# A shift product and a later transpose for the small expert of each pair, in a decoder trunk whose expert weights stream

## Chip, cores and metric

One core of a Trainium2 chip runs the whole program in one launch. The metric is the device time in microseconds (us).

## The reference, cut to what matters

Two decoder layers on 256 tokens of width 1024. The second layer ends in eight SwiGLU experts of width 3584, of which each token uses two:

```python
def swiglu(h, w_gate, w_up, w_down):
    a = jnp.einsum('bsd,df->bsf', h, w_gate)
    b = jnp.einsum('bsd,df->bsf', h, w_up)
    return jnp.einsum('bsf,fd->bsd', jax.nn.silu(a) * b, w_down)
...
for e in range(N_EXPERTS):
    y = y + combine[..., e:e + 1].astype(h.dtype) * swiglu(h, w_gate[e], w_up[e], w_down[e])
```

The change lies in this part alone.

## The kernel before

**Units.** The weights of the experts come as 336 units of 1 MB (128 x 2048 numbers). A unit has the same way each time. SyncE issues its load into one of 6 buffers `raw`, as soon as the buffer's last unit is through. ScalarE rounds it into one of 4 buffers `whi` (L548). VectorE writes the rest of the rounding into one of 3 buffers `wlo` (L921); that frees the `raw` buffer. TensorE multiplies by both parts. Each of the two instructions on a unit is called a cut here; ScalarE and VectorE do the cuts in the order of the units, between their other work, and all engines work through a list in program order.

**Pairs and steps.** Experts are taken in 4 pairs, each a large one (up to 128 tokens) and a small one (up to 64). A pair has 7 steps of 512 hidden columns and 84 units, numbered 0 to 83 here; 0' is unit 0 of the next pair. In a step TensorE does, two units each: up sums of the large expert (`B_UA`), up sums of the small one (`B_UB`), gate sums of the large one (`B_GA`), gate sums of the small one (`B_GB`), then the down products of the step before, large and small. The first step of a pair has no down products, so it has units 0 to 7; step 1 has 8 to 19, and so on; 80 to 83 are the last down products. Between two pairs TensorE gathers the tokens of the next pair (`gather`, 32 products with a selection matrix, into the banks of `B_UA`, `B_UB`, `B_GA`, `B_GB` in turn), then scatters the results of the last one, and turns the selection matrix (`put_turned`).

**The large expert** is simple: ScalarE takes silu of the gate bank (`large_silu`), VectorE multiplies by the up bank, TensorE turns the product (`large_t`, 4 transposes), ScalarE rounds it into `thi` (`large_thi`), VectorE writes the rest into `tlo` (`large_tlo`).

**The small expert** has rows to spare. The high and the low part of its 64 tokens stand side by side as one operand of 128 columns, so one product with `whi` gives both (L1873), the low part's in the bank's lower 64 rows; a second product with `wlo` goes to the upper 64 rows (L1874). The sum is upper rows plus lower rows, which lie on other partitions. The kernel before adds them while turning. ScalarE copies both banks out (`sums_of`, L810). TensorE, in `fold` at the end of the step, turns the up sums (L1915, 4 transposes) and multiplies the gate sums by a matrix of two identities (L1919), which turns and adds at once. VectorE adds the turned halves (`small_up`, L1379), ScalarE takes silu (L815), VectorE multiplies (`small_mul`, L1385), ScalarE rounds (`small_thi`, L820) and VectorE writes the rest (`small_tlo`, L1391), all four on 128 x 256 turned numbers, in the step after.

Of the kernel before, what the change touches and what calls it, by code (L numbers as in the profile page):

```python
# [28 lines left out]
P = 128  # L29
# [5 lines left out]
FCH = 512  # L35
# [130 lines left out]
def trunk(nc, x, mem, rel_bias_table, mem_norm, norm_mix, norm_ffn, final_norm, swa_w_in, swa_sinks,  # L166
# [16 lines left out]
    with ctx:  # L183
# [39 lines left out]
        with ExitStack() as glu:  # L223
# [10 lines left out]
            small_h = sb("small_h", [P, 2, FT * HALF], scope=glu)  # L234
            put = sb("put", [P, 2, SEQ], F32R, scope=glu)
            gate = sb("gate", [P, 2], scope=glu)
            both_halves = sb("both_halves", [P, HALF], scope=glu)
# [49 lines left out]
        halves_set, sums_out, folded = sem("halves_set"), sem("sums_out"), sem("folded")  # L287
        up_turned, up_added = sem("up_turned"), sem("up_added")
        silu_b, act_b, thi_b, tlo_b = sem("silu_b"), sem("act_b"), sem("thi_b"), sem("tlo_b")
# [71 lines left out]
        def small_folded(part):  # L361

            return ps[:, B_GB, (1 - part) * FT * HALF:(2 - part) * FT * HALF]

        def turned_half(bank, half):

            return ps[:, bank, :].rearrange("p (k t) -> p k t", k=FT)[:, :, half * HALF:(half + 1) * HALF]

        def turned_both(bank):

            return ps[:, bank, :].rearrange("p (k two t) -> p k t two", k=FT, two=2)

        def small_act():

            return small_h[:, 1, :].rearrange("p (k t) -> p k t", k=FT)

        def small_sums(part):

            return (act_h, silu)[part][:, 1, :].rearrange("p (k t) -> p k t", k=FT)
# [156 lines left out]
        def _(act):  # L536
# [270 lines left out]
            def sums_of(part, unit):  # L807

                act.wait_ge(units_done, unit)
                act.activation(small_sums(part), four((B_UB, B_GB)[part]), ACT.Copy).then_inc(sums_out, 1)  # L810

            def small_silu(pair, s):

                act.wait_ge(folded, STEPS * pair + s + 1)
                act.activation(small_h[:, 0, :], small_folded(1), ACT.Silu).then_inc(silu_b, 1)  # L815

            def small_thi(pair, s):

                act.wait_ge(act_b, STEPS * pair + s + 1)
                act.activation(small_t(0), small_act(), ACT.Copy).then_inc(thi_b, 1)  # L820

            def experts(pair, first=False, final=False):
# [18 lines left out]
                sums_of(0, pair_unit(pair, 5))  # L841
                cut(MOE0 + 9, r)
                sums_of(1, pair_unit(pair, 7))
                put_out(pair)
                with act.Fori(1, STEPS) as s:
                    c, rs = MOE0 - 4, r + 2 * s
                    unit = pair_unit(pair, 12 * s - 4)
                    cut(c + 2, rs)
                    small_silu(pair, s - 1)
                    for i in range(3, 5):  # L850
                        cut(c + i, rs)
                    small_thi(pair, s - 1)
                    for i in range(5, 7):
                        cut(c + i, rs)
                    sums_of(0, unit + 3)
# [5 lines left out]
                    sums_of(1, unit + 7)  # L861
# [5 lines left out]
                small_silu(pair, STEPS - 1)  # L867
                if final:
                    small_thi(pair, STEPS - 1)
                    cut(MOE0 + PAIR_UNITS - 1, r)  # L870
                else:
                    cut(MOE0 + PAIR_UNITS - 1, r)
                    small_thi(pair, STEPS - 1)
                    cut(MOE0 + PAIR_UNITS, r)
# [30 lines left out]
        def _(dve):  # L905
# [333 lines left out]
            dve.tensor_tensor(both_halves[:, :], ident[:, 0:HALF], ident[:, HALF:P], ALU.add).then_inc(halves_set, 1)  # L1239
# [136 lines left out]
            def small_up(pair, s):  # L1376

                dve.wait_ge(up_turned, STEPS * pair + s + 1)
                dve.tensor_reduce(small_act(), turned_both(B_UB), mybir.AxisListType.X, ALU.add).then_inc(up_added, 1)  # L1379

            def small_mul(pair, s):

                dve.wait_ge(silu_b, STEPS * pair + s + 1)
                dve.wait_ge(up_added, STEPS * pair + s + 1)
                dve.tensor_tensor(small_h[:, 1, :], small_h[:, 1, :], small_h[:, 0, :], ALU.mult)\  # L1385
                    .then_inc(act_b, 1)

            def small_tlo(pair, s):

                dve.wait_ge(thi_b, STEPS * pair + s + 1)  # L1390
                dve.tensor_tensor(small_t(1), small_act(), small_t(0).bitcast(F32), ALU.subtract).then_inc(tlo_b, 1)  # L1391

            def experts(pair, first=False, final=False):
# [17 lines left out]
                with dve.Fori(1, STEPS) as s:  # L1411
# [10 lines left out]
                    for i in range(5, 9):  # L1422
# [9 lines left out]
                small_up(pair, STEPS - 1)  # L1432
                if final:
                    small_mul(pair, STEPS - 1)
                    cut(MOE0 + PAIR_UNITS - 2, r)
                    small_tlo(pair, STEPS - 1)
                    cut(MOE0 + PAIR_UNITS - 1, r)
                else:
                    cut(MOE0 + PAIR_UNITS - 2, r)
                    small_mul(pair, STEPS - 1)  # L1440
                    cut(MOE0 + PAIR_UNITS - 1, r)
                    small_tlo(pair, STEPS - 1)
                    cut(MOE0 + PAIR_UNITS, r)
# [32 lines left out]
        def _(pe):  # L1476
# [434 lines left out]
            def fold(pair, s):  # L1911

                pe.wait_ge(sums_out, 2 * (STEPS * pair + s) + 1)
                for j in range(FT):
                    last = pe.transpose(ps[:, B_UB, j * P:(j + 1) * P], small_sums(0)[:, j, :], ident)  # L1915
                last.then_inc(up_turned, 1)
                pe.wait_ge(sums_out, 2 * (STEPS * pair + s) + 2)
                for j in range(FT):
                    last = pe.matmul(small_folded(1)[:, j * HALF:(j + 1) * HALF], small_sums(1)[:, j, :],  # L1919
                                     both_halves[:, :], start=True, stop=True)  # L1920
                last.then_inc(folded, 1)
# [12 lines left out]
            def experts(pair, first=False, final=False):  # L1934
# [12 lines left out]
                for i in range(2):  # L1947
                    small_in(MOE0 + 6 + i, r, B_GB, i)
# [3 lines left out]
                fold(pair, 0)  # L1952

                def step(s, begin=False):
# [3 lines left out]
                    pe.wait_ge(up_added, STEPS * pair + s)  # L1958
# [5 lines left out]
                    pe.wait_ge(act_b, STEPS * pair + s)  # L1964
# [7 lines left out]
                    pe.wait_ge(tlo_b, STEPS * pair + s)  # L1972
                    for i in range(2):
                        small_out(c + 10 + i, rs, i, begin=begin)
                    fold(pair, s)
# [5 lines left out]
                for i in range(2):  # L1981
                    large_out(MOE0 + PAIR_UNITS - 4 + i, r, i, True)
                if not final:
                    gather(pair + 1)
# [9 lines left out]
            pe.wait_ge(halves_set, 1)  # L1994
# [36 lines left out]
```

## Time and profile before

| | |
|---|---|
| time, median of 3 runs | 1361.1 us (1360.14 to 1362.15) |
| the profiled execution | 1362.48 us, of which its span is 1360.7 us |
| busy share of the span | TensorE 98%, VectorE 83%, ScalarE 71% |
| DMA | 433.26 MB, mean 318 GB/s; 422 GB/s in most steps of the experts |
| granted TensorE clock | 0.998 of full speed over the span |

Durations in the rows are of one execution. A matmul's duration reaches into the next one's; what one costs in a row of many is the distance from start to start. The same goes for short instructions on VectorE and ScalarE.

### The profile page before, as it was taken

The numbers are of one execution on the slowest core, as the hardware profiler recorded it, in microseconds if no ns is written. First come the engines' busy times: TensorE is split into PE (matmuls) and PEld (weight loads), VectorE is DVE, ScalarE is ACT, GpSimd is POOL, SyncE is SP. The second block draws the span as 40 slices with busy tenths as digits, with TensorE's granted clock in tenths as the row PEclk, the third lists the DMA queues.
The fourth block names the chain that finished last, engine by engine and source line by source line (L and its number), as shares of the span: only waits on it lengthen the run. The fifth ranks groups of instructions, "written<-read, shape, count | busy, mean of one in ns | idle before, by whom it ended". The sixth has DMA issues, their size and how long they took to land.

```text
span 1360.7 us, 18862 instructions
## 1 busy us (share of the span) xinstructions
PE 1338.6 (98%) x6489; PEld 1068.8 (79%) x6489; DVE 1130.1 (83%) x998; ACT 966.0 (71%) x904; POOL 13.7 (1%) x26
## 2 busy tenths in 40 slices
PE   9999999999999999999999999999999999999997
PEld 7877888888787787777777777777777778777775
DVE  6576544444655789999999999999999999999998
ACT  6554533333454478888888888888888887888886
POOL 1100000000000000000000000000000000000000
PEclk9999999999999999999999999999999999999999
DMA  9813555555351049999999999999999999999994
GB/s 377 315 69 118 209 188 188 191 188 194 130 218 61 18 190 413 421 422 422 422 409 359 419 422 421 423 421 371 405 422 422 422 422 396 385 421 422 421 423 178
DMA packets 61401, 433.26 MB, mean 318 GB/s; under 512 B 7066, under 2 KB 7241, under 8 KB 10032
## 3 DMA queue, kind: packets, MB, share of 16 engines
q1 hardware_dynamic: 59312, 426.80, 77.6%
q0 software_dynamic: 1888, 5.78, 1.3%
q8 instruction: 26, 0.43, 0.1%
q10 hardware_dynamic: 160, 0.14, 0.0%
q14 instruction: 15, 0.12, 0.0%
HBM read 431.60 MB, written 1.09 MB: 318 GB/s over the span
## 4 chain that ended last, share of the span: by engine, by line
PE 89%; DVE 5%; DMA 2%; issue 2%; ACT 2%; DVEq 0%; ACTq 0%; SPq 0%
PE ps L1478 19%; PE ps L1479 19%; PE ps L1480 19%; PE ps L1874 6%; PE ps L1873 6%; PE ps L1888 3%; PE ps L1889 3%; DVE wlo L921 3%; PE ps L1919 2%; DMA raw<-in_moe_down 1%; PE ps L1807 1%; PE ps L1576 1%; PE ps L1603 1%; PE ps L1485 1%; PE ps L1915 1%
## 5 line engine op out<-in xcount | busy, mean ns | idle before, releaser
L921 DVE TENSOR_TENSOR wlo<-raw,whi 128x2048 fp32r<-128x2048 f32 (+1 forms) x403 | 908.9, 2283 | 101.9 <-PE ps L1480 63.8
L548 ACT ACTIVATE whi<-raw 128x2048 fp32r<-128x2048 f32 (+1 forms) x403 | 765.3, 1915 | 118.9 <-PE ps L1480 44.2
L1478 PE MATMUL ps<-whi,xhi 128*128 128x512 f32 (+1 forms) x880 | 346.6, 394 | 6.1 <-DVE wlo L921 2.6
L1479 PE MATMUL ps<-wlo,xhi 128*128 128x512 f32 (+1 forms) x880 | 342.2, 389 | 0.0
L1480 PE MATMUL ps<-whi,xlo 128*128 128x512 f32 (+1 forms) x880 | 342.0, 389 | 0.0
L1478 PEld LDWEIGHTS ps<-whi,xhi 128*128 128x128 f32 x880 | 165.2, 188 | 45.7 <-DVE wlo L921 7.3
L1480 PEld LDWEIGHTS ps<-whi,xlo 128*128 128x128 f32 x880 | 165.2, 188 | 34.3
L1479 PEld LDWEIGHTS ps<-wlo,xhi 128*128 128x128 f32 x880 | 165.3, 188 | 32.4
L1874 PE MATMUL ps<-wlo,xhi 128*64 128x512 f32 x392 | 155.2, 396 | 0.0
L1873 PE MATMUL ps<-whi,xhi 128*128 128x512 f32 x392 | 153.6, 392 | 0.0
L1478 PE MATMUL ps<-whi,thi 128*128 128x512 f32 x320 | 127.1, 397 | 0.1
L1480 PE MATMUL ps<-whi,tlo 128*128 128x512 f32 x320 | 124.9, 390 | 0.0
L1479 PE MATMUL ps<-wlo,thi 128*128 128x512 f32 x320 | 124.9, 390 | 0.0
L1873 PEld LDWEIGHTS ps<-whi,xhi 128*128 128x128 f32 x392 | 73.6, 188 | 34.3 <-DVE wlo L921 0.8
L1888 PE MATMUL ps<-wlo,thi 128*64 128x512 f32 x216 | 86.4, 400 | 0.1
L1889 PE MATMUL ps<-whi,thi 128*128 128x512 f32 x216 | 84.8, 392 | 0.0
L1478 PEld LDWEIGHTS ps<-whi,thi 128*128 128x128 f32 x320 | 60.0, 188 | 17.3 <-DVE wlo L921 5.2
L1480 PEld LDWEIGHTS ps<-whi,tlo 128*128 128x128 f32 x320 | 60.1, 188 | 13.0
L1479 PEld LDWEIGHTS ps<-wlo,thi 128*128 128x128 f32 x320 | 60.1, 188 | 11.7
L1874 PEld LDWEIGHTS ps<-wlo,xhi 128*64 128x64 f32 x392 | 52.7, 134 | 17.4
L1889 PEld LDWEIGHTS ps<-whi,thi 128*128 128x128 f32 x216 | 40.6, 188 | 18.5
L643 ACT ACTIVATE silu<-ps,stats 128x512 f32<-128x512 f32 x14 | 9.7, 690 | 57.0 <-PE ps L1480 57.0
(251 smaller groups left out, 1078.1 us busy)
## 6 DMA issues: line engine op xcount, KB each, us to landing
raw<-in_moe_up SPq DMA_DIRECT2D x112, 1024.0 KB, 9.3
raw<-in_moe_gate SPq DMA_DIRECT2D x112, 1024.0 KB, 9.8
raw<-in_moe_down SPq DMA_DIRECT2D x112, 1024.0 KB, 9.6
raw<-in_ffn_up SPq DMA_DIRECT2D x14, 1024.0 KB, 4.8
raw<-in_ffn_gate SPq DMA_DIRECT2D x14, 1024.0 KB, 4.8
raw<-in_ffn_down SPq DMA_DIRECT2D x14, 1024.0 KB, 4.8
raw<-in_dil_w_in SPq DMA_DIRECT2D x10, 1024.0 KB, 4.7
raw<-in_swa_w_in SPq DMA_DIRECT2D x4, 1024.0 KB, 19.5
```

The source lines that it names most:

```text
L548: act.activation(whi[:, c % HIS, 0:span(c)], raw[:, c % RAW, 0:span(c)], ACT.Copy).then_inc(hi_ready, 1)
L921: dve.tensor_tensor(wlo[:, c % LOS, 0:n], raw[:, c % RAW, 0:n], whi[:, c % HIS, 0:n].bitcast(F32), ALU.subtract).then_inc(lo_ready, 1)
L1478: pe.matmul(dst, ahi, bhi, start=start, stop=False)
L1479: pe.matmul(dst, ahi, blo, start=False, stop=False)
L1480: return pe.matmul(dst, alo, bhi, start=False, stop=stop)
L1485: pe.matmul(ps[:, bank, 0:SEQ], ident, mats[:, 0:SEQ], start=True, stop=True)
L1576: last = pe.matmul(dst, qk[half, pair % 2, qb * P:(qb + 1) * P], qk[half, pair % 2, SEQ:SEQ + nk], start=True, stop=True)
L1873: pe.matmul(ps[:, bank, :], both, hi, start=kt == 0, stop=False)
L1874: last = pe.matmul(ps[0:HALF, bank, :], own, lo, start=False, stop=False)
L1888: pe.matmul(ps[0:HALF, B_Y[1][b], :], thi[:, ft, P:P + HALF], wlo[:, c % LOS, cols], start=False, stop=False)
L1889: return pe.matmul(ps[:, B_Y[1][b], :], thi[:, ft, P:2 * P], whi[:, c % HIS, cols], start=False, stop=stop)
L1919: last = pe.matmul(small_folded(1)[:, j * HALF:(j + 1) * HALF], small_sums(1)[:, j, :], both_halves[:, :], start=True, stop=True)
```

## The change

`small_up` and both products of the old `fold` go. ScalarE copies each bank of sums into one tile `low_sums` in the rounded 32-bit format. TensorE then multiplies it by `lower` (128 x 64, the identity's right half), which shifts the lower 64 rows up, and adds the result to the upper rows of the same bank: one product per bank. The two no longer stand together at the step's end: the up bank's comes after the large gate units, the gate bank's between the two large down units. ScalarE takes silu over the whole bank, VectorE multiplies 128 x 512 from PSUM, and TensorE turns the finished activation (`small_turn`, 4 transposes) after the second unit of the next step; ScalarE and VectorE then round out of PSUM. ScalarE's silu moves from behind the third cut of the next step to the end of its own step, its rounding from two cuts later to three; VectorE's `small_tlo` moves one cut later in a step, and at a pair's end from before the cut of unit 0' to behind it.

```diff
 # ScalarE
-                act.activation(small_sums(part), four((B_UB, B_GB)[part]), ACT.Copy).then_inc(sums_out, 1)
+                act.activation(low_sums[:, :], ps[:, (B_UB, B_GB)[part], :], ACT.Copy).then_inc(low_out, 1)
...
-                act.activation(small_h[:, 0, :], small_folded(1), ACT.Silu).then_inc(silu_b, 1)
+                act.activation(silu[:, 1, :], ps[:, B_GB, :], ACT.Silu).then_inc(silu_b, 1)
...
-                act.wait_ge(act_b, STEPS * pair + s + 1)
-                act.activation(small_t(0), small_act(), ACT.Copy).then_inc(thi_b, 1)
+                act.wait_ge(turned_b, STEPS * pair + s + 1)
+                act.activation(small_t(0), small_turned(), ACT.Copy).then_inc(thi_b, 1)
...
                 put_out(pair)
+                small_silu(pair, 0)
                 with act.Fori(1, STEPS) as s:
...
-                    cut(c + 2, rs)
-                    small_silu(pair, s - 1)
-                    for i in range(3, 5):
+                    for i in range(2, 6):
                         cut(c + i, rs)
                     small_thi(pair, s - 1)
...
                     cut(c + 13, rs)
+                    small_silu(pair, s)
 # VectorE
-                dve.tensor_tensor(small_h[:, 1, :], small_h[:, 1, :], small_h[:, 0, :], ALU.mult)\
+                dve.tensor_tensor(act_h[:, 1, :], ps[:, B_UB, :], silu[:, 1, :], ALU.mult)\
...
-                dve.tensor_tensor(small_t(1), small_act(), small_t(0).bitcast(F32), ALU.subtract).then_inc(tlo_b, 1)
+                dve.tensor_tensor(small_t(1), small_turned(), small_t(0).bitcast(F32), ALU.subtract).then_inc(tlo_b, 1)
...
                     cut(c + 1, rs)
-                    small_up(pair, s - 1)
-                    cut(c + 2, rs)
                     small_mul(pair, s - 1)
-                    for i in range(3, 5):
+                    for i in range(2, 6):
                         cut(c + i, rs)
                     small_tlo(pair, s - 1)
 # TensorE, gather
-                    if kt == 1 and not first:
-                        pe.wait_ge(up_added, STEPS * pair)
                     if kt == KT - 3 and not first:
-                        pe.wait_ge(act_b, STEPS * pair)
+                        pe.wait_ge(tlo_b, STEPS * pair)
 # TensorE
+            def fold(pair, s, part):
+                pe.wait_ge(low_out, 2 * (STEPS * pair + s) + part + 1)
+                last = pe.matmul(ps[0:HALF, (B_UB, B_GB)[part], :], lower[:, :], low_sums[:, :], start=False, stop=True,
+                                 skip_group_check=True)
...
+            def small_turn(pair, s):
+                pe.wait_ge(act_b, STEPS * pair + s + 1)
                 for j in range(FT):
+                    last = pe.transpose(ps[:, B_GB, j * P:(j + 1) * P], act_h[:, 1, j * P:(j + 1) * P], ident)
+                last.then_inc(turned_b, 1)
...
-                for i in range(2):
-                    small_in(MOE0 + 6 + i, r, B_GB, i)
+                small_in(MOE0 + 6, r, B_GB, 0)
+                fold(pair, 0, 0)
+                small_in(MOE0 + 7, r, B_GB, 1)
...
                 put_turned(pair)
-                fold(pair, 0)
+                fold(pair, 0, 1)
...
-                    pe.wait_ge(up_added, STEPS * pair + s)
+                    small_turn(pair, s - 1)
...
-                    pe.wait_ge(act_b, STEPS * pair + s)
+                    fold(pair, s, 0)
+                    pe.wait_ge(tlo_b, STEPS * pair + s)
...
-                    for i in range(2):
-                        large_out(c + 8 + i, rs, i, begin=begin)
+                    large_out(c + 8, rs, 0, begin=begin)
+                    fold(pair, s, 1)
+                    large_out(c + 9, rs, 1, begin=begin)
```

Three places of the program's order bear on what follows. First TensorE at the end of a pair that is not the last, from the last product of unit 81 over the gather to unit 82; before:

```order
L1480 MATMUL ps<-whi,tlo 128x512
L1807 MATMUL ps<-pick,nhi 128x256 [waits pick_ready]
...
L1807 MATMUL ps<-pick,nhi 128x256 [waits up_added]
...
L1807 MATMUL ps<-pick,nhi 128x256 [waits act_b]
...
L1888 MATMUL ps<-wlo,thi 64x512 [waits lo_ready,tlo_b]
```

The same place in the change (other line numbers, since lines went):

```order
L1448 MATMUL ps<-whi,tlo 128x512
L1889 MATMUL ps<-mats,act_h 128x128 [waits act_b]
L1889 MATMUL ps<-mats,act_h 128x128 x3
L1775 MATMUL ps<-pick,nhi 128x256 [waits pick_ready]
...
L1775 MATMUL ps<-pick,nhi 128x256 [waits tlo_b]
...
L1854 MATMUL ps<-wlo,thi 64x512 [waits lo_ready,tlo_b]
```

The transposes now stand ahead of the gather, and after 24 of the gather's 32 products TensorE waits for `tlo_b`, the small expert's last instruction on VectorE, where it waited for `act_b`, the multiplication.

Second, VectorE at the same place, from the cut of unit 80 to the first piece of the gathered tokens; before:

```order
L921 TENSOR_TENSOR wlo<-raw,whi 128x2048 [waits units_done,hi_ready]
L1373 TENSOR_TENSOR tlo<-ps,thi 128x4x128 [waits thi_a]
L921 TENSOR_TENSOR wlo<-raw,whi 128x2048 [waits units_done,hi_ready]
L1379 TENSOR_REDUCE small_h<-ps 128x256 [waits up_turned]
L921 TENSOR_TENSOR wlo<-raw,whi 128x2048 [waits units_done,hi_ready]
L1385 TENSOR_TENSOR small_h<-small_h 128x256 [waits up_added,silu_b]
L921 TENSOR_TENSOR wlo<-raw,whi 128x2048 [waits units_done,hi_ready]
L1391 TENSOR_TENSOR thi<-small_h,thi 128x4x64 [waits thi_b]
L921 TENSOR_TENSOR wlo<-raw,whi 128x2048 [waits units_done,hi_ready]
L1344 TENSOR_TENSOR xlo<-ps,xhi 128x2x128 [waits gxhi]
```

In the change:

```order
L901 TENSOR_TENSOR wlo<-raw,whi 128x2048 [waits units_done,hi_ready]
L1353 TENSOR_TENSOR tlo<-ps,thi 128x4x128 [waits thi_a]
L901 TENSOR_TENSOR wlo<-raw,whi 128x2048 [waits units_done,hi_ready]
L1359 TENSOR_TENSOR act_h<-ps,silu 128x512 [waits silu_b]
L901 TENSOR_TENSOR wlo<-raw,whi 128x2048 [waits units_done,hi_ready] x3
L1365 TENSOR_TENSOR thi<-ps,thi 128x4x64 [waits thi_b]
L1324 TENSOR_TENSOR xlo<-ps,xhi 128x2x128 [waits gxhi]
```

The rest of the small expert's rounding (`thi<-...`, which gives `tlo_b`) stands behind three cuts and not between the last two.

Third, ScalarE at the start of a pair, from the copy of the first step's gate sums to the cut of unit 10; before:

```order
L810 ACTIVATE silu<-ps 128x512 [waits units_done]
L787 ACTIVATE put<-ps 128x512 [waits put_done]
L788 ACTIVATE gate<-ps 128x2
...
L548 ACTIVATE whi<-raw 128x2048 [waits units_done]
L815 ACTIVATE small_h<-ps 128x256 [waits folded]
```

In the change:

```order
L793 ACTIVATE low_sums<-ps 128x512 [waits units_done]
L770 ACTIVATE put<-ps 128x512 [waits put_done]
L771 ACTIVATE gate<-ps 128x2
L798 ACTIVATE silu<-ps 128x512 [waits folded]
...
L531 ACTIVATE whi<-raw 128x2048 [waits units_done]
```

The silu now stands ahead of that cut, and waits for a product that TensorE does behind the one that `put` waits for.

## Rows read from the trace of the kernel before

**Rows 1.** Stretches: start:end, length, busy us per engine, clock, DMA share, GB/s.

```profile
634.86:664.70 29.84, 29.84 (x138) 22.74 (x137) 29.23 (x18) 25.54 (x19) 0.00 (x0) 1.00 1.01 422
...
694.95:731.40 36.45, 36.35 (x180) 28.88 (x179) 36.16 (x35) 28.52 (x25) 0.00 (x0) 1.00 0.95 376
731.40:761.32 29.92, 29.92 (x147) 23.80 (x146) 28.98 (x19) 26.13 (x22) 0.00 (x0) 1.00 0.98 388
...
1033.99:1063.24 29.25, 29.25 (x137) 22.97 (x136) 29.00 (x19) 25.06 (x19) 0.00 (x0) 1.00 1.01 422
```

**Rows 2.** DMA issues, KB each, us to landing; then landing of issues from 715 to 730.

```profile
raw<-in_moe_up SPq DMA_DIRECT2D x112, 1024.0 KB, 9.3
...
raw<-in_ffn_up SPq DMA_DIRECT2D x14, 1024.0 KB, 4.8
...
DMA to landing us min/median/max: 5.6/6.2/6.9
```

**Rows 3.** Timeline of ScalarE in a step: start, us, instruction, [idle before it, releaser].

```profile
605.75 1.92 ACT L548 ACTIVATE whi<-raw 128x2048 fp32r<-128x2048 f32 x1 [0.57 <-DMA raw<-in_moe_up]
...
627.46 0.57 ACT L810 ACTIVATE silu<-ps 128x512 f32<-128x512 f32 x1
```

**Rows 4.** Timeline of TensorE in that step.

```profile
604.93 0.60 PE L1915 MATMUL ps<-mats,act_h 128*128 128x128 f32 x4
605.36 1.00 PE L1919 MATMUL ps<-both_halves,silu 128*128 128x64 f32 x8
606.18 0.48 PE L1478 MATMUL ps<-whi,xhi 128*128 128x512 f32 x1
...
627.81 0.45 PE L1478 MATMUL ps<-whi,thi 128*128 128x512 f32 x1
...
630.64 0.60 PE L1927 MATMUL ps<-mats,act_h 128*128 128x128 f32 x4
630.99 0.48 PE L1888 MATMUL ps<-wlo,thi 128*64 128x512 f32 x1
```

**Rows 5.** Timeline of VectorE: one row of a step, then the first pair's end.

```profile
624.82 0.68 DVE L1368 TENSOR_TENSOR act_h<-ps,silu 128x512 f32<-128x512 f32 x1
...
695.55 2.28 DVE L921 TENSOR_TENSOR wlo<-raw,whi 128x2048 fp32r<-128x2048 f32 x1
697.75 0.69 DVE L1379 TENSOR_REDUCE small_h<-ps 128x256 f32<-128x512 f32 x1
698.35 2.28 DVE L921 TENSOR_TENSOR wlo<-raw,whi 128x2048 fp32r<-128x2048 f32 x1
700.55 0.42 DVE L1385 TENSOR_TENSOR small_h<-small_h 128x256 f32<-128x256 f32 x1
700.88 2.29 DVE L921 TENSOR_TENSOR wlo<-raw,whi 128x2048 fp32r<-128x2048 f32 x1
...
703.42 2.29 DVE L921 TENSOR_TENSOR wlo<-raw,whi 128x2048 fp32r<-128x2048 f32 x1
705.62 0.42 DVE L1344 TENSOR_TENSOR xlo<-ps,xhi 128x256 fp32r<-128x256 f32 x1
...
735.82 2.29 DVE L921 TENSOR_TENSOR wlo<-raw,whi 128x2048 fp32r<-128x2048 f32 x1 [0.94 <-ACT whi L548]
```

**Rows 6.** Timeline of TensorE at the first pair's end.

```profile
701.26 0.28 PE L1807 MATMUL ps<-pick,nhi 128*128 128x256 f32 x1
...
705.09 0.40 PE L1888 MATMUL ps<-wlo,thi 128*64 128x512 f32 x1
```

**Rows 7.** Timeline of ScalarE from there to the second pair's cut of unit 10.

```profile
707.40 3.72 ACT L548 ACTIVATE whi<-raw 128x2048 fp32r<-128x2048 f32 x2
...
733.23 0.60 ACT L787 ACTIVATE put<-ps 128x512 fp32r<-128x512 f32 x1 [0.63 <-PE ps L1825]
733.72 0.17 ACT L788 ACTIVATE gate<-ps 128x2 f32<-128x2 f32 x1
733.77 1.92 ACT L548 ACTIVATE whi<-raw 128x2048 fp32r<-128x2048 f32 x1
```

More of the change, by code:

```diff
@@ L359, in small_t, with small_turned @@
             return thi[:, :, P + HALF * part:P + HALF * (part + 1)]
[L361 to L379, printed above, removed]
+        def small_turned():
+            return ps[:, B_GB, :].rearrange("p (k t) -> p k t", k=FT)[:, :, 0:HALF]
         def pair_unit(pair, i):
@@ L847, in experts @@
                     unit = pair_unit(pair, 12 * s - 4)
-                    cut(c + 2, rs)
-                    small_silu(pair, s - 1)
-                    for i in range(3, 5):
+                    for i in range(2, 6):
                         cut(c + i, rs)
                     small_thi(pair, s - 1)
-                    for i in range(5, 7):
-                        cut(c + i, rs)
-                    sums_of(0, unit + 3)
+                    cut(c + 6, rs)
+                    low_sums_of(0, unit + 3)
                     for i in range(7, 9):
@@ L860, in experts @@
                         cut(c + i, rs)
-                    sums_of(1, unit + 7)
+                    low_sums_of(1, unit + 7)
                     for i in range(11, 13):
@@ L865, in experts @@
                     cut(c + 13, rs)
+                    small_silu(pair, s)
                 cut(MOE0 + PAIR_UNITS - 2, r)
-                small_silu(pair, STEPS - 1)
                 if final:
                     small_thi(pair, STEPS - 1)
-                    cut(MOE0 + PAIR_UNITS - 1, r)
-                else:
-                    cut(MOE0 + PAIR_UNITS - 1, r)
+                cut(MOE0 + PAIR_UNITS - 1, r)
+                if not final:
+                    cut(MOE0 + PAIR_UNITS, r)
                     small_thi(pair, STEPS - 1)
-                    cut(MOE0 + PAIR_UNITS, r)
                     gather_hi(pair + 1)
@@ L1431, in experts @@
                 cut(MOE0 + PAIR_UNITS - 3, r)
-                small_up(pair, STEPS - 1)
+                small_mul(pair, STEPS - 1)
+                cut(MOE0 + PAIR_UNITS - 2, r)
                 if final:
-                    small_mul(pair, STEPS - 1)
-                    cut(MOE0 + PAIR_UNITS - 2, r)
                     small_tlo(pair, STEPS - 1)
[L1437 to L1441, printed above, removed]
+                cut(MOE0 + PAIR_UNITS - 1, r)
+                if not final:
+                    cut(MOE0 + PAIR_UNITS, r)
                     small_tlo(pair, STEPS - 1)
-                    cut(MOE0 + PAIR_UNITS, r)
                     gather_lo(pair + 1)
@@ L1909, in small_out_by_halves @@
                             last.then_inc(y_half, 1)
-            def fold(pair, s):
-                pe.wait_ge(sums_out, 2 * (STEPS * pair + s) + 1)
-                for j in range(FT):
[L1915 to L1921, printed above, removed]
+            def fold(pair, s, part):
+                pe.wait_ge(low_out, 2 * (STEPS * pair + s) + part + 1)
+                last = pe.matmul(ps[0:HALF, (B_UB, B_GB)[part], :], lower[:, :], low_sums[:, :], start=False, stop=True,
+                                 skip_group_check=True)
+                if part == 1:
+                    last.then_inc(folded, 1)
+            def small_turn(pair, s):
+                pe.wait_ge(act_b, STEPS * pair + s + 1)
+                for j in range(FT):
+                    last = pe.transpose(ps[:, B_GB, j * P:(j + 1) * P], act_h[:, 1, j * P:(j + 1) * P], ident)
+                last.then_inc(turned_b, 1)
             def large_t(pair, s):
@@ L1980, in experts @@
                 pe.wait_ge(tlo_a, STEPS * pair + STEPS)
-                for i in range(2):
-                    large_out(MOE0 + PAIR_UNITS - 4 + i, r, i, True)
+                large_out(MOE0 + PAIR_UNITS - 4, r, 0, True)
+                if final:
+                    small_turn(pair, STEPS - 1)
+                large_out(MOE0 + PAIR_UNITS - 3, r, 1, True)
                 if not final:
+                    small_turn(pair, STEPS - 1)
                     gather(pair + 1)
```

27 lines of the change are left out of this document (10 added, 17 removed).

## Prediction

> **What bounds the kernel now.** I read the stretches by step first. A middle step takes 29.84 us, with TensorE busy all the time, VectorE 29.23 us, and DMA at 422 GB/s [rows 1]. All three look like the bound, so the next views must tell them apart. A step loads 12 units of 1.0486 MB; at 422 GB/s that is 29.82 us, the step's own length. A load lands 9.3 us after its issue here, and 4.8 us where the engines are less busy, in the dense part [rows 2]: at 2.486 us a unit, nearly four loads are on their way at any time, so DMA never lacks work. And ScalarE's cut waits 0.57 us for its load [rows 3]. So a middle step is bound by DMA; VectorE and TensorE are a few tenths short of it.
>
> At a pair's end this breaks. The step from 694.95 takes 36.45 us at 376 GB/s and the next one 29.92 at 388 [rows 1]. DMA loses 36.45 x 46/422 + 29.92 x 34/422 = 6.4 us there. The reader is to see why: loads wait for `raw` buffers, VectorE's cut frees these, and over the two steps VectorE falls 36.45 + 29.92 - 2 x 29.83 = 6.7 us behind a bound-by-DMA pace. Nearly all of its lateness, 6.4 of 6.7, becomes lost DMA time. After that DMA runs at its rate until the next pair's end and gives nothing back. So of the experts' time only what moves the cuts around the three pair ends (and the start and the tail) counts.
>
> **The change in a middle step.** TensorE: the old `fold` took 606.18 - 604.93 = 1.25 us [rows 4]. New are two products of 512 columns, at 0.23 us each (twelve of that kind from 627.81 to 630.64), and four transposes, 0.35 us as for the large expert (630.64 to 630.99): 0.81. It saves 0.44 us. VectorE: the reduction goes, 0.60 us from start to start (697.75 to 698.35); the product grows from 128 x 256, 0.33 us (700.55 to 700.88), to 128 x 512 out of PSUM, a 0.68 us instruction like the reduction's 0.69, so 0.60; `small_tlo` keeps its 256 columns [rows 5]. It saves 0.33 us. ScalarE: silu grows to 512 columns, 0.49 us (733.23 to 733.72) [rows 7]; it fits into the 0.57 us in which ScalarE waits for its load. The two copies stay. All this I cost at 0, since DMA covers it; if the cover were gone, VectorE's 0.33 x 28 = 9.2 us would be the gain.
>
> One new wait falls here: the second product needs ScalarE's copy of the gate sums, which runs from 627.46 to about 628.04, while TensorE would be there at 627.81 [rows 3, 4]. Some 0.25 us, with the second large down unit queued behind it: less than the 0.44 saved. Also 0.
>
> `small_tlo` now reads PSUM where it read SBUF. The rows have both: 0.42 us for 256 columns out of SBUF (700.55) and 0.42 us out of PSUM (705.62) [rows 5], so I change nothing. The Trainium skill ("VectorE: DVE Perf Modes", section "The TRN2 errata") gives a VectorE instruction 62 cycles more out of PSUM than out of SBUF, an estimate of 0.06 us each; by it the sum below would be 0.2 us higher.
>
> **The change at a pair's end**, by the clock of the first one. VectorE cuts unit 81 from 695.55 to 697.75 [rows 5]. Then, new: product to 698.35, three cuts of 2.2 us to 704.95, `small_tlo` 0.42: `tlo_b` at 705.37. ScalarE's share of it (transposes at 701.26 + 0.35, then 0.4 us of rounding, about 702.4) is ready long before.
>
> TensorE: before, the gather ran from 701.26 to 705.09, 32 products without a stall [rows 6]. Now the four transposes come first, 701.61; 24 products are done at 701.61 + 24/32 x 3.83 = 704.48; there it waits until about 705.42, 0.94 us; the last 8 end at 706.38. That is **1.29 us late**, not hidden: ScalarE copies the last gathered tokens, then makes the results' high part, and only then cuts unit 1' at 707.40 [rows 7], which VectorE and TensorE wait for. Late next are the cuts of 1' to 9', the scatter and the turning of the selection matrix, all in one chain.
>
> ScalarE then reads that turned matrix at 733.23 [rows 7]. Ahead of it TensorE now has one product more, 0.23: 734.75. The put and gate copies take 0.54, to 735.29; then silu, 0.49, stands ahead of the cut of unit 10'. It starts at 735.8 instead of 733.77, **2.0 us late**. VectorE was already waiting 0.94 us for this cut (735.82) [rows 5], so it passes on in full. Behind it VectorE gains: 0.33 for the product, now done in the wait, and 0.33 for `small_tlo`, until that comes a cut later. Cuts 11' to 16' are 1.3 to 1.7 us late.
>
> So `raw` buffers are freed 1.3 to 2.0 us later through the whole stretch in which DMA lacks loads. Loads with fewer others on their way land sooner, in 5.6 to 6.9 us instead of 9.3 [rows 2], and swallow some. The bounds are 0.7 us (half of the cuts' lateness) and 2.0 (all of the latest cut's). I take 1.5, near the upper one, because 6.4 of 6.7 us passed on before.
>
> **Start and tail.** The first pair has no wait in its gather. I take 0 there. In the last pair the transposes stand between the large down units and the last cuts follow the last load: 0 as well, with 0.1 us either way.
>
> **Sum.** Three pair ends x 1.5 = +4.5 us, bounds +2.1 and +6.0. The profiled execution's 1362.48 us (span 1360.7 and 1.8 around it) would become 1367.0. It is 1.4 above the runs' median, so against that median I forecast 1361.1 + 4.5 = **1365.6 us**, 1363.2 to 1367.1 by the bounds.
>
> **The rivals.** 0.2% is 2.7 us, about what a measurement of this kernel can tell from no change.
>
> *The loads swallow it.* If DMA has loads enough left in the stretch, or the wait in the gather is short because VectorE reaches `small_tlo` earlier than I work out, 0 to 0.5 us is lost per end: 1361 to 1362.5. For it: landing times have 3 us to give. Against it: 6.4 of 6.7.
>
> *Faster.* VectorE's 0.33 us a step reaches DMA where VectorE and not DMA paces: at the pair ends (two such steps each, 3 x 0.66 = 2.0 us) and in steps like the one from 1033.99, 29.25 us [rows 1], under DMA's pace (some four of these, 1.3 us). That gives 1361.1 - 3.3 = 1357.8. It decides if `tlo_b` comes before 704.5, so 0.9 us sooner than my sum has it, and the silu is not what the cut of 10' waits for. The order of cuts speaks against both.
>
> *Much slower.* The new product between the large down units waits for ScalarE in every step. My 0.25 us is covered; if ScalarE's copy came 1 us later, TensorE would lose some 0.5 us in each of 24 steps: 1373. Against it: ScalarE has 0.57 us of idle time a cut.
>
> **How the numbers follow.** Chances: forecast 0.50, swallowed 0.22, faster 0.18, much slower 0.10. Within 0.2% (1358.4 to 1363.8): 0.07 of the forecast, 0.20 of the swallowed, 0.04 of the faster case, 0.31. Faster: 0.14. Slower: 0.43 + 0.02 + 0.10 = 0.55. The range 1359.0 to 1369.0 leaves out about 0.10 below and 0.08 above; the forecast's own is 1363.2 to 1367.1.
>
> **What would show it.** In the changed profile: middle steps of 29.8 us at 422 GB/s; a stall of about 0.9 us in the gather behind its 24th product, ended by VectorE; at the second pair's start silu between the gate copy and the cut of unit 10', and that cut some 2 us later after the pair's end than before; the steps around pair ends at fewer GB/s. I am wrong if the gather has no stall, if DMA's rate there is not lower, or if middle steps leave 29.8 us either way.

## The result, and the profile after

The changed kernel takes **1365.08 us** (median of 20 runs, 1363.35 to 1369.0) where the kernel before takes 1362.02 (20 runs, 1360.14 to 1366.09). The ratio is 1.0024, with a 95% interval of 1.0018 to 1.0031: 3.06 us slower. I had forecast +4.5 us and 1365.6. The profiled execution took 1364.82 us, with a span of 1363.0.

The page shows none of it: the busy shares are those of before within a per cent.

```profile
PE 1334.0 (98%) x6321; PEld 1050.3 (77%) x6321; DVE 1123.1 (82%) x970; ACT 971.4 (71%) x904; POOL 13.7 (1%) x26
```

The stretches do. These are of the changed kernel, cut at the same instruction as [rows 1] (`large_tlo` of each step), with the same columns; a middle step, the first pair end, and the next two steps:

```profile
633.62:663.47 29.85, 29.59 (x132) 22.15 (x131) 29.00 (x18) 25.75 (x19) 0.00 (x0) 1.00 1.01 422
...
693.70:731.57 37.87, 36.48 (x176) 28.58 (x176) 36.03 (x34) 28.65 (x25) 0.00 (x0) 1.00 0.93 372
731.57:761.89 30.32, 30.32 (x143) 23.41 (x142) 28.73 (x18) 26.17 (x22) 0.00 (x0) 1.00 0.96 383
761.89:790.44 28.55, 28.55 (x131) 22.13 (x129) 28.55 (x18) 25.15 (x18) 0.00 (x0) 1.00 1.01 421
```

and, of the kernel before, the one of these stretches that stood in no row of mine:

```profile
761.32:790.21 28.89, 28.89 (x136) 22.69 (x135) 28.89 (x18) 24.90 (x18) 0.00 (x0) 1.00 1.02 422
```

The middle step is what it was: 29.85 us at 422 GB/s against 29.84 [rows 1]. The stretch over the pair end grows from 36.45 to 37.87 us and falls from 376 to 372 GB/s, the next one grows from 29.92 to 30.32 and falls from 388 to 383. The third goes the other way: 28.89 to 28.55 us. In both kernels VectorE is busy for the whole of it, but DMA runs at its rate there too, at 422 and 421 GB/s. The other two pair ends are alike: 36.06 + 29.92 + 28.90 became 37.32 + 30.32 + 28.55, and 36.55 + 29.92 + 28.90 became 37.30 + 30.32 + 28.55. The stretches of the three ends lengthen by 1.48, 1.31 and 0.80 us, 3.6 in all.

A longer stretch is not yet lost time, since DMA can load in it. Reckoned as in the prediction, as length times the shortfall from 422 GB/s, DMA loses time in the first two stretches of an end alone: 6.4, 5.5 and 5.1 us before, 7.3, 6.8 and 6.3 us now, 3.5 us more in all. (The second end had 382 and 393 GB/s and has 376 and 384, the third had 394 and 385 and has 383 and 382.)

Where they lose it, at the first one. TensorE in the gather, with its 24th and 25th product and the first one behind it (answers to [rows 6]):

```profile
703.20 0.28 PE L1775 MATMUL ps<-pick,nlo 128*128 128x256 f32 x1
704.17 0.39 PE L1775 MATMUL ps<-pick,nhi 128*128 128x256 f32 x1 [0.69 <-DVE thi L1365]
...
705.23 0.40 PE L1854 MATMUL ps<-wlo,thi 128*64 128x512 f32 x1
```

Two neighbours stand 0.12 us apart there, these two 0.97: a stall of 0.85 us. It ends with VectorE's `small_tlo` (L1365), which stands behind three cuts in a row; and at the next pair's start VectorE waits again (answers to [rows 5]):

```profile
697.10 6.68 DVE L901 TENSOR_TENSOR wlo<-raw,whi 128x2048 fp32r<-128x2048 f32 x3
703.70 0.42 DVE L1365 TENSOR_TENSOR thi<-ps,thi 128x256 fp32r<-128x256 f32 x1
...
734.84 0.69 DVE L1359 TENSOR_TENSOR act_h<-ps,silu 128x512 f32<-128x512 f32 x1 [0.39 <-ACT silu L798]
736.73 8.90 DVE L901 TENSOR_TENSOR wlo<-raw,whi 128x2048 fp32r<-128x2048 f32 x4 [1.19 <-PE ps L1448]
```

The last row's four cuts begin with that of unit 10'. It waits 1.19 us; the view names TensorE, but ScalarE's half of the same cut, below, ends only just before (734.68 and one cut of 1.9 us). ScalarE (answers to [rows 7]):

```profile
705.42 0.49 ACT L764 ACTIVATE xhi<-ps 128x384 fp32r<-128x384 f32 x1 [1.42 <-PE ps L1775]
706.38 1.27 ACT L776 ACTIVATE yhi<-ps,gate 128x512 fp32r<-128x512 f32 x2 [0.46 <-issue]
707.53 3.72 ACT L531 ACTIVATE whi<-raw 128x2048 fp32r<-128x2048 f32 x2
...
733.66 0.60 ACT L770 ACTIVATE put<-ps 128x512 fp32r<-128x512 f32 x1 [0.63 <-PE ps L1791]
734.15 0.17 ACT L771 ACTIVATE gate<-ps 128x2 f32<-128x2 f32 x1
734.20 0.61 ACT L798 ACTIVATE silu<-ps 128x512 f32<-128x512 f32 x1
734.68 7.33 ACT L531 ACTIVATE whi<-raw 128x2048 fp32r<-128x2048 f32 x4
```

Silu (L798) stands between the gate copy and the cut of 10'. Counted from the start of the stretch over the pair end, that cut starts after 734.68 - 693.70 = 40.98 us; before, it was 733.77 - 694.95 = 38.82 [rows 1, 7]. It is 2.16 us late, and VectorE's half with it (43.03 against 735.82 - 694.95 = 40.87 [rows 5]).

The loads feel it. SyncE waits for VectorE's cuts, which free the `raw` buffers. These are its waits over the first two stretches of this end (who waits for whom, us in total, times, longest), before and then in the changed kernel:

```profile
SPq L414 <- DVE wlo L921: 53.3, 24, 5.5
```

```profile
SPq L397 <- DVE wlo L901: 55.1, 24, 7.6
```

Of the waits in the experts of the changed kernel (from 500 to 1310 us), these two are among the new ones:

```profile
PEld ps L1880 <- ACT low_sums L793: 6.5, 14, 0.5
...
PEld ps L1775 <- DVE thi L1365: 2.6, 3, 0.9
```

The first is the fold's second product in the middle steps, the second the gather's stall, once at each pair end. By the totals the first is the larger one, so it is a rival that must be tried.

### The profile page after: what moved, and what is told of

Same layout as the page of the kernel before. It is cut to its first block, busy times and chain, and to the rows that moved or that the text cites. A ratio compares the mean times of both kernels' runs of the same rounds, so it can differ in the third digit from the quotient of the medians.

```text
span 1363.0 us, 18483 instructions
## 1 busy us (share of the span) xinstructions
PE 1334.0 (98%) x6321; PEld 1050.3 (77%) x6321; DVE 1123.1 (82%) x970; ACT 971.4 (71%) x904; POOL 13.7 (1%) x26
## 4 chain that ended last, share of the span: by engine, by line
PE 61%; DMA 14%; DVE 10%; issue 8%; ACT 6%; ACTq 0%; DVEq 0%; SPq 0%
PE ps L1446 14%; PE ps L1448 14%; PE ps L1447 14%; DVE wlo L901 7%; DMA raw<-in_moe_down 7%; DMA raw<-in_moe_gate 4%; DMA raw<-in_moe_up 4%; ACT whi L531 3%; PE ps L1840 3%; PE ps L1839 3%; PE ps L1854 1%; PE ps L1855 1%; PE ps L1544 1%; PE ps L1571 1%; PE ps L1453 1%
## 6 DMA issues: line engine op xcount, KB each, us to landing
raw<-in_swa_w_in SPq DMA_DIRECT2D x4, 1024.0 KB, 19.7
```

## The experiments

**Theory.** Middle steps end with the loads, and nothing done there counts. At a pair end VectorE's lateness holds up the `raw` buffers, and about three quarters of what a late instruction costs VectorE there is lost (a guess to be tested; the measured 3.06 us are about half of 3 x 2.16). **Rivals:** the fold's wait in the middle steps is the cost; or a stall of the gather is hidden and only silu counts, or the other way round. The ratios below are to the kernel before, measured beside each run, with 95% intervals.

**1. `tlo_early`: the changed kernel with VectorE's order at pair ends undone.**

```diff
                 if not final:
-                    cut(MOE0 + PAIR_UNITS, r)
                     small_tlo(pair, STEPS - 1)
+                    cut(MOE0 + PAIR_UNITS, r)
```

> The changed kernel (1365.1 us) with one order undone on VectorE: at the three pair ends small_tlo runs ahead of the cut of unit 0' again, so that the gather's 25th product finds its tlo_b signal. My theory (lateness of VectorE at a pair end is passed on to the loads, about three quarters of each us): the stall of 0.7 to 0.9 us behind the gather's 24th product is gone, the gather ends 0.9 us earlier, and three ends give back 3 x 0.9 x 0.75 = 2.0 us: 1363.1 us. The rival that the cost sits in the folds of the middle steps: 1365.1 us, no change. The rival that the stall is hidden because ScalarE and VectorE have cuts to do meanwhile: also 1365.1, with the stall gone from the waits.

Measured: 1363.15 us, ratio 1.0006 (0.9997 to 1.0015), disjoint from the changed kernel's. What is left of the change without the stall is 1.15 us over the kernel before, with an interval from -0.4 to 2.0. The gather runs through, its 24th and 25th product and the next row:

```profile
704.46 0.28 PE L1775 MATMUL ps<-pick,nlo 128*128 128x256 f32 x1
704.58 0.28 PE L1775 MATMUL ps<-pick,nhi 128*128 128x256 f32 x1
...
705.53 0.40 PE L1854 MATMUL ps<-wlo,thi 128*64 128x512 f32 x1
```

The three stretches over a pair end are 36.89, 36.45 and 36.38 us instead of 37.87, 37.32 and 37.30; the next steps stay at 30.31 to 30.33. The stall was not hidden. About 1.9 of 3 x 0.85 us comes back. The cut of 10' is still late, on VectorE 737.00 - 694.96 = 42.04 us after the start of the stretch against 40.87 before:

```profile
737.00 6.70 DVE L901 TENSOR_TENSOR wlo<-raw,whi 128x2048 fp32r<-128x2048 f32 x3 [1.19 <-PE ps L1448]
```

**2. `silu_behind`: the cut of 10' ahead of the first silu, and of the copies of put and gate.** The first looped step is written out on both engines, so that only the order there changes.

```diff
 # ScalarE, start of a pair
-                put_out(pair)
+                cut(MOE0 + 10, r)
                 small_silu(pair, 0)
+                put_out(pair)
 # VectorE, first step of the loop
                     cut(c + 1, rs)
+                    cut(c + 2, rs)
                     small_mul(pair, s - 1)
-                    for i in range(2, 6):
+                    for i in range(3, 6):
```

> The changed kernel (1365.1 us) with the first step of each pair written out so that ScalarE runs the cut of 10' ahead of the first silu and of the copies of put and gate, and VectorE runs its cut of 10' ahead of the small expert's product. My theory: VectorE's cut of 10' starts about 1.9 us earlier and its cut of 11' about 1.25 us earlier; three quarters of 1.25 us at three ends is 2.8 us: 1362.3 us. The rival that only the gather's stall costs: 1365.1. The rival of the folds in the middle steps: 1365.1.

Measured: 1362.33 us, ratio 1.0004 (0.9995 to 1.0013). That is 2.8 us less than the changed kernel, and it comes in the other place: the stretch over the end stays (37.82 us), and the step behind it falls by 1.0 us:

```profile
731.45:760.76 29.31, 29.31 (x140) 22.96 (x139) 28.72 (x17) 25.54 (x21) 0.00 (x0) 1.00 0.99 393
```

VectorE's cut of 10' now starts 734.84 - 693.63 = 41.21 us after the start of the stretch over the pair end, 1.82 us sooner than in the changed kernel:

```profile
734.84 2.29 DVE L907 TENSOR_TENSOR wlo<-raw,whi 128x2048 fp32r<-128x2048 f32 x1 [0.51 <-ACT whi L531]
```

Silu is only a part of this. In the changed kernel ScalarE waits 0.63 us for TensorE's turned matrix ahead of this cut and takes 0.54 for put and gate, then 0.48 for silu; the first two stood ahead of the cut in the kernel before as well [rows 7]. The edit moves all three. So 2.8 us is what the whole reordering gives back, and what silu costs there by itself no run shows.

**3. `both`: the two together.**

> The changed kernel with both edits: small_tlo ahead of the cut of 0', and the cut of 10' ahead of the first silu. My theory adds the two: 2.15 us less lateness at each of three ends, three quarters of it passed on, 4.8 us: 1360.3 us, which is 1.7 us under the kernel before, since the first pair's 1.25 us stays. If the two overlap (the loads catch up with either one) the sum is nearer to the larger one: 1362 us. The folds rival: 1365.1.

Measured: 1360.14 us, ratio 0.9987 (0.9978 to 0.9996): they add up (1.9 + 2.8 against 4.9), and the version is faster than either kernel. Here the first pair end has 36.93, 29.31 and 28.84 us. The expectation put the time under that of the kernel before down to a shorter first pair; experiment 7 takes this back. What the trace has is VectorE's cut of 10' at 733.94 - 693.62 = 40.32 us after the start of the stretch, 0.55 ahead of the kernel before (40.87), as the copies of put and gate no longer stand in front of it:

```profile
733.94 2.29 DVE L907 TENSOR_TENSOR wlo<-raw,whi 128x2048 fp32r<-128x2048 f32 x1 [0.50 <-ACT whi L531]
```

Whether the kernel before would gain as much by this order alone was not run, so the 1.9 us under it cannot be put down to the change.

**4. `before_tlo_late`: the kernel before with the wait alone.**

```diff
 # VectorE, end of a pair
-                    small_tlo(pair, STEPS - 1)
                     cut(MOE0 + PAIR_UNITS, r)
+                    small_tlo(pair, STEPS - 1)
 # TensorE, gather
-                        pe.wait_ge(act_b, STEPS * pair)
+                        pe.wait_ge(tlo_b, STEPS * pair)
```

> The kernel before (1362.0 us) with only the wait of the change put in: at the pair ends VectorE runs small_tlo behind the cut of 0', and the gather's 25th product waits for it. The stall is longer here, as the cut of -1 and the cut of 0' lie ahead of it: 2.0 to 2.5 us at each end by the rows of the kernel before. My theory, three quarters passed on: 3 x 2.2 x 0.75 = 5.0 us, 1367.0 us. The rival that a stall of the gather is hidden: 1362.0 us. In both, the middle steps and the first pair stay as before.

Measured: 1367.68 us, ratio 1.0036 (1.0022 to 1.005). The 24th and 25th product:

```profile
703.74 0.28 PE L1807 MATMUL ps<-pick,nlo 128*128 128x256 f32 x1
705.65 0.39 PE L1807 MATMUL ps<-pick,nhi 128*128 128x256 f32 x1 [1.63 <-DVE thi L1391]
```

A stall of 1.91 - 0.12 = 1.79 us, a little under the 2.0 to 2.5 expected, and 5.7 us lost over three ends: 1.9 each. So the wait alone makes a kernel slower. By the median it costs the whole of itself, but the interval, 3.0 to 6.8 us, also holds the three quarters that I had put in (4.0).

**5. `fold_behind`: the wait in the middle steps taken away.**

```diff
-                    fold(pair, s, 1)
                     large_out(c + 9, rs, 1, begin=begin)
+                    fold(pair, s, 1)
```

> The changed kernel (1365.1 us) with the second fold product of every step moved behind the second large_out, where ScalarE's copy of the sums has long been done: the waits of TensorE on low_sums in the middle steps (14 of them, up to 0.5 us, in the changed kernel's trace) are gone. My theory: the middle steps end with the loads, so 1365.1 us, no change. The rival that these waits are what the change costs: 14 x 0.46 us is 6.5 us in the waits, and up to 3 us of it comes back: 1362 us.

Measured: 1365.03 us, ratio 1.0026 (1.0017 to 1.0035), no change. In its waits, where the 6.5 us of L1880 are gone, others have grown:

```profile
PEld ps L1446 <- DVE wlo L901: 20.9, 53, 1.4
...
ACT whi L531 <- PE ps L1448: 11.8, 23, 0.9
```

The changed kernel had 15.4 us in 32 such waits of TensorE for VectorE's cuts. In a step that ends with the loads a wait taken away turns up elsewhere. The rival falls.

**6. and 7. `later_dose` and `first_dose`: VectorE's saving given back.**

```diff
                     for i in range(2, 6):
                         cut(c + i, rs)
+                    if not first:   # first_dose: if first
+                        dose(1)     # 0.33 us, a 128x256 sum into a used piece of silu
                     small_tlo(pair, s - 1)
```

> The changed kernel (1365.1 us) with a sum of two 128x256 pieces that nobody reads put on VectorE behind the cut of c+5 in each of the six looped steps of the three later pairs: it puts back the 0.33 us a step that the change took off VectorE. By the traces the first two steps after a pair end have VectorE at work without a pause (30.32 and 28.55 us), and there each 0.33 us counts while the later steps end with the loads: 3 x 2 x 0.33 x 0.75 = 1.5 us, 1366.6 us. The rival that VectorE's saving is hidden everywhere, as my prediction priced it: 1365.1 us.

> The changed kernel (1365.1 us) with the same 0.33 us of VectorE work put back in the six looped steps of the first pair alone. If the 1.25 us by which the changed kernel's first pair was shorter in its trace comes from VectorE's two early steps there (28.9 and 29.4 us before, 28.6 and 28.5 after), about 0.7 to 1.2 us are lost again: 1366.0 us. The rival: the first pair as a whole ends with the loads, and the 1.25 us is what one execution differs from another (the kernel before with only the wait, whose first pair is word for word that of before, took 176.9 us from its first step to its last, against 178.1 in before and 176.8 in the changed kernel): 1365.1 us.

Measured: 1366.33 us, ratio 1.0035 (1.0021 to 1.0049), and 1365.27 us, ratio 1.0025 (1.0016 to 1.0034). The medians are what the first expectation and the second's rival said; 1.25 us is within the intervals, so the rows must speak. In `later_dose` the three steps behind the first pair end are

```profile
731.99:762.64 30.65, 30.65 (x144) 23.52 (x143) 29.07 (x19) 26.41 (x22) 0.00 (x0) 1.00 0.96 380
762.64:791.53 28.89, 28.89 (x131) 22.29 (x131) 28.89 (x19) 25.49 (x19) 0.00 (x0) 1.00 1.01 423
791.53:820.52 28.99, 28.99 (x132) 22.36 (x131) 28.98 (x19) 25.10 (x18) 0.00 (x0) 1.00 1.01 422
```

and the last of them was, in the changed kernel,

```profile
790.44:820.09 29.65, 29.65 (x136) 22.86 (x135) 28.92 (x18) 25.65 (x19) 0.00 (x0) 1.00 1.01 422
```

The first two are 0.33 and 0.34 us longer than the changed kernel's 30.32 and 28.55, the dose itself. But the third is 0.66 us shorter: the second and third together take 57.88 us against 58.20, and at the other two ends 57.8 against 57.6 and 58.3. So what the dose adds to the second step, where DMA is at 423 GB/s, the step behind it gives back. Only in the first step, at 380 GB/s, can the dose count; three times 0.33 us would fit the median, but the intervals leave open whether even that was lost. (The expectation has VectorE at work without a pause in that first step; it is busy for 28.73 of the changed kernel's 30.32 us.) In `first_dose` the first steps lengthen too (28.88 against 28.56), but the pair from its first step to its last does not. That stretch in `first_dose`:

```profile
517.65:694.31 176.66, 175.73 (x780) 132.99 (x780) 175.17 (x108) 153.87 (x111) 0.00 (x0) 1.00 1.01 421
```

in `before_tlo_late`, whose first pair is that of before:

```profile
517.75:694.65 176.90, 176.71 (x818) 137.14 (x817) 175.02 (x107) 152.75 (x110) 0.00 (x0) 1.00 1.01 420
```

and in the kernel before:

```profile
516.88:694.95 178.07, 177.83 (x819) 136.65 (x817) 175.47 (x108) 152.84 (x110) 0.00 (x0) 1.00 1.01 420
```

The same instructions took 176.90 and 178.07 us. The changed kernel's 176.79 there, 1.28 us under the kernel before, had looked to me like a gain; it is about what one execution differs from another.

**8. `middle_dose`: 0.67 us of VectorE work more in the steps 3 to 5 of each pair.**

```diff
+                step(1)
+                step(2)
+                with dve.Fori(3, STEPS - 1) as s:
+                    step(s, True)   # dose(2) behind cut(c + 5)
+                step(STEPS - 1)
```

> The changed kernel (1365.1 us) with 0.67 us of VectorE work that nobody reads added to each of the steps 3 to 5 of all four pairs, 12 steps, 8 us in all. My theory: VectorE has 28.55 us of work in a step there and the loads take 29.84, so 0.67 us fits and the time stays 1365.1 us. The rival that VectorE's work counts wherever it is: +8 us, 1373 us; at three quarters +6, 1371 us.

Measured: 1365.8 us, ratio 1.0023 (1.0014 to 1.0032). A dosed step (VectorE's busy time is the third of the five):

```profile
634.84:664.60 29.76, 29.67 (x131) 21.99 (x130) 29.49 (x19) 25.64 (x19) 0.00 (x0) 1.00 1.02 423
```

Eight us of work vanish: VectorE's busy time rises from 29.00 to 29.49 us, the step stays.

**9. to 12. A better version.** In `both` VectorE still waits 0.50 us for the cut of 10', as ScalarE copies the second sums first. `both_more` puts the cut ahead of that copy and the fold's second product behind unit 8'; `sums_behind` does only the former.

```diff
 # ScalarE, both_more and sums_behind
-                low_sums_of(1, pair_unit(pair, 7))
                 cut(MOE0 + 10, r)
+                low_sums_of(1, pair_unit(pair, 7))
                 small_silu(pair, 0)
 # TensorE, both_more only
                 put_turned(pair)
-                fold(pair, 0, 1)
...
                     unit_in(c, rs, 1, (B_UA,), 0)
+                    if begin:
+                        fold(pair, 0, 1)
                     unit_in(c + 1, rs, 1, (B_UA,), 1)
```

> The version with both orders mended (1360.1 us), and at the start of each pair ScalarE's cut of 10' ahead of the copy of the second sums as well, with the fold's second product behind unit 8' on TensorE: VectorE's wait of 0.50 us for the cut of 10' in that version's trace is gone. My theory, three quarters of each us of VectorE at a pair end: 3 x 0.5 x 0.75 = 1.1 us, 1359.0 us. The rival that the lateness is then TensorE's, which frees VectorE's slots: 1360.1 us or a little more.

Measured: 1365.36 us, ratio 1.0026 (1.0016 to 1.0036), 5.2 us slower than `both`. ScalarE and then VectorE at the second pair's start:

```profile
733.72 0.59 ACT L793 ACTIVATE low_sums<-ps 128x512 fp32r<-128x512 f32 x1
737.42 0.60 ACT L798 ACTIVATE silu<-ps 128x512 f32<-128x512 f32 x1 [3.10 <-PE ps L1892]
```

```profile
738.05 0.69 DVE L1365 TENSOR_TENSOR act_h<-ps,silu 128x512 f32<-128x512 f32 x1 [0.74 <-ACT silu L798]
740.40 6.70 DVE L907 TENSOR_TENSOR wlo<-raw,whi 128x2048 fp32r<-128x2048 f32 x3 [1.67 <-ACT whi L531]
```

My expectation fell: the wait had moved, not gone. Silu stands 3.10 us for the product that I had put behind a unit, the cuts of 11' and later stand behind silu, and VectorE waits 0.74 + 1.67 us where it had waited 0.50. At 1.9 us more for each end, 5.2 us is 90% of it.

> The version with both orders mended (1360.1 us) and ScalarE's cut of 10' ahead of the copy of the second sums, with the fold's second product left where it was. In the run before (1365.4 us) that product stood behind unit 8' and the silu waited 3.1 us for it; here it should wait only some 0.3 us for the copy. My theory: VectorE's wait of 0.50 us for the cut of 10' goes, no other takes its place, 3 x 0.5 x 0.75 = 1.1 us: 1359.0 us. The rival that the copy, now about a cut later, holds TensorE ahead of unit 8' and the silu with it: 1360 to 1362 us.

Measured: 1358.01 us, ratio 0.9969 (0.9957 to 0.9981).

> The version with both orders mended once more, on the same chip as the next one. By its first run (0.9987 of before): 1360.1 us. The next one's first run was 0.9969 of before on another chip, and the two intervals overlap; this run is there to tell them apart.

> The version with the copy of the second sums behind the cut of 10' as well, beside the one above. Its trace shows the 0.50 us wait gone, but the first step of a pair 0.27 us longer (29.59 against 29.31 us), as VectorE then waits 0.28 us for TensorE before the cut of 12'. If only what VectorE has at the end of that step counts, the two are the same, 1360.1 us; if the earlier cuts of 10' and 11' count, 1358 to 1359 us, as in its first run.

Measured on one chip: 1359.36 us, ratio 0.9983 (0.9974 to 0.9992), and 1358.21 us, ratio 0.9973 (0.9962 to 0.9984). VectorE in `sums_behind` after the second pair's start:

```profile
732.04 4.49 DVE L907 TENSOR_TENSOR wlo<-raw,whi 128x2048 fp32r<-128x2048 f32 x2
...
739.64 2.29 DVE L907 TENSOR_TENSOR wlo<-raw,whi 128x2048 fp32r<-128x2048 f32 x1 [0.28 <-PE ps L1460]
```

The cut of 10' follows that of 9' without a pause, and half of the gain is waited away at 12'. The first step of the pair is longer than in `both`, and yet DMA loses less in it, 29.59 x 19/422 = 1.3 us against 29.31 x 29/422 = 2.0; in `sums_behind` and in `both`:

```profile
731.43:761.02 29.59, 29.49 (x140) 23.08 (x139) 28.95 (x18) 25.40 (x21) 0.00 (x0) 1.00 1.00 403
```

```profile
730.55:759.86 29.31, 29.31 (x140) 22.96 (x139) 28.73 (x17) 25.54 (x21) 0.00 (x0) 1.00 1.00 393
```

The medians say 1.15 us faster than `both`, but the intervals overlap: whether this last step pays stays open. Both versions are faster than the kernel before.

## Why the prediction was right, and by how much

**What bounds the kernel: right.** Middle steps stayed at 29.85 us and 422 GB/s; taking a wait out of them (`fold_behind`) or adding 8 us of VectorE work (`middle_dose`) changed nothing. The Trainium skill ("Perfetto Trace Analysis", section "Roofline") puts the ceiling of a core that is active alone at about 435 GB/s, that of its 16 DMA engines. The 422 of these steps, 3% below it, agree with that.

**The stall in the gather: right.** 0.85 us behind the 24th product against 0.94 worked out, ended by VectorE. `tlo_early` takes back 1.9 us by moving that one instruction.

**Silu ahead of the cut of 10': right in its order and in the lateness.** That cut is 2.16 us late against 2.0, and VectorE takes over all of it. In `tlo_early`, with the stall gone, VectorE's cut is still 1.17 us late; the prediction's transposes, product and silu come to 0.35 + 0.23 + 0.49 = 1.07. What silu's share costs in time is not shown, since `silu_behind` moves the copies of put and gate as well.

**The step that failed in size is the term for a pair end**, 1.5 us. Measured it is 3.06 / 3 = 1.0 us (0.8 to 1.4 by the interval). In the rows DMA loses 0.9, 1.3 and 1.3 us more at the three ends, 3.5 in all, and 2.8 by the traces of `fold_behind` and `first_dose`, whose pair ends are the changed kernel's. The term lies within its bounds of 0.7 and 2.0: about half of the 2.16 us of lateness is lost. I took a value near the upper bound because "6.4 of 6.7 us passed on before", and that ratio cannot carry it. Both numbers are the length of the same two stretches less the time of their loads at 422 GB/s, once for the bytes that were moved and once for two steps' units, so they come out nearly alike whatever the cause. The choice between the bounds was a guess. That loads which land sooner take up the rest fits, but no run shows it by itself.

The words that DMA afterwards "gives nothing back" hold. The second step behind an end, in which VectorE is busy throughout, got 0.34 us shorter, but DMA is at its rate there in both kernels. From the start of that step to the next pair's end (after the last, to the last `large_tlo`) it is 148.55, 147.09 and 148.87 us before and 148.13, 147.49 and 147.76 after: shorter, longer and shorter. `later_dose` lengthens this step, and the next one gives the time back.

**The rivals.** "The loads swallow it" had at most 0.5 us an end; the interval begins at 0.8. "Faster" needed a gather without a stall and a cut of 10' that does not wait for silu, and neither came. "Much slower" came down to waits of at most 0.5 us that cost nothing (`fold_behind`).

**Luck.** The time, 1365.6 us, is nearer to the measured 1365.08 than the change is, 4.5 to 3.06: the 1361.1 that I started from, a median of 3 runs, was 0.9 us under that of the 20.

**Start and tail: right at 0.** The first pair's 1.28 us less in the changed trace tempted me to say otherwise; `first_dose` and `before_tlo_late` speak against it. From the last `large_tlo` to the end it is 22.42 us before (1338.28 to 1360.7) and 22.47 after (1340.53 to 1363.0).

**How much of a us of lateness is lost** is by the medians about 0.75 of the stall in `tlo_early`, all of it in `before_tlo_late`, 0.9 in `both_more`; the intervals do not tell these apart. The better measure is the time that DMA loses in the first two stretches of the three ends, reckoned as above from one trace each: 16.9 us in the kernel before and 20.4 in the changed one, 18.3 in `tlo_early`, 17.0 in `silu_behind`, 15.5 in `both`, 14.0 in `sums_behind`, 19.7 in `fold_behind` and in `first_dose`, 19.6 in `both_more`, 20.7 in `middle_dose`, 20.8 in `later_dose`, 21.4 in `before_tlo_late`. Taken off the median time, it leaves between 1344.0 and 1346.3 us in all of them.

**PSUM as a source.** `small_tlo` takes 0.42 us out of PSUM (703.70), the same as 128x256 out of SBUF took before (700.55 in [rows 5]). The Trainium skill ("VectorE: DVE Perf Modes", section "The TRN2 errata") would have it 62 cycles longer; this trace disagrees, and the 0.2 us that hung on it drop out.

## What to carry to other kernels

Where steps end with the loads, an edit is priced by what it does at the few places where the loads starve: follow the order of every engine there, above all which instruction now stands ahead of the one that frees a buffer, and count there the time that DMA loses and not the length of a step. A step that VectorE fills while DMA is at its rate is no such place: 0.34 us more or less in it was worth nothing. A large total in the list of waits is no cost by itself: 6.5 us of waits spread over middle steps were worth nothing, 2.6 us at three pair ends were worth 1.9. And an order can be worth more than a saving: the same instructions with `small_tlo` and the cuts of 10' moved at the pair ends ran 0.13 to 0.17% faster than the kernel before, where the change as it stood ran 0.24% slower. Before such a gain is put down to the change, the same order has to be tried in the kernel before, which was not done here.

## What was not expected of the hardware

The same first pair, instruction for instruction, took 178.07 us in one execution and 176.90 in another, at 420 GB/s in both; 0.87 of the 1.17 us between them is a later start (516.88 and 517.75). The changed kernel and `tlo_early`, whose first pairs are the same too, reach the end of it 693.70 and 694.96 us into their spans. Differences of 1 us between two traces are no evidence here, even where a story fits them.
